# Reciprocal roots taken on one value per token, tokens on partitions, in an eight-core encoder trunk

### What does this kernel compute?

```python
def rms_norm(x, g):                        # before and after every layer, and on the memory
    y = x * lax.rsqrt(jnp.mean(x * x, -1, keepdims=True) + RMS_EPS)
    return y * g
...
def layer_norm(x, g, b):                   # after the convolution
    mean = jnp.mean(x, -1, keepdims=True)
    var = jnp.mean(jnp.square(x - mean), -1, keepdims=True)
    return (x - mean) * lax.rsqrt(var + LN_EPS) * g + b
...
    # RWKV, per direction and head of 64 features
    kk = k * kg
    kk = kk * lax.rsqrt(jnp.maximum(jnp.sum(kk * kk, -1, keepdims=True), 1e-24))
...
    y = wkv[0] + wkv[1]                    # group norm over a head
    mean = jnp.mean(y, -1, keepdims=True)
    var = jnp.mean(jnp.square(y - mean), -1, keepdims=True)
    y = (y - mean) * lax.rsqrt(var + GN_EPS)
```

### What was edited?

The sums are computed with the activations as the stationary operand and one column of ones (or two columns, one for each head) as the moving one, so that tokens lie on partitions and there is one value per token. Scale and epsilon go into ScalarE's square root, which reads PSUM; VectorE takes the reciprocal of a few columns; TensorE spreads the result over the features' partitions by a matmul of the broadcast root with the identity, and the consumers read it from PSUM. The order of steps in the plans is changed along with it. The diff, cut to its core:

```diff
-BEHIND_STEPS = share((GATES_BEHIND[1] - GATES_LATE[1] + 3) * KD, 6)
-
-
-
-PE_PLAN = ({"S0": "p", "S1": "pg", "A2": "g", "A3": "U", "B1": "p", "B2": "p", "B3": "pp", "B4": "pp", "B5": "p",
-            "R0": "p", "U0": "p", "M0": "B", "M1": "Kp"},
+BEHIND_STEPS = share((GATES_BEHIND[1] - GATES_LATE[1] + 3) * KD, 8)
+
+
+
+PE_PLAN = ({"S0": "p", "S1": "pg", "A2": "g", "A3": "g", "A4": "U", "B1": "p", "B2": "p", "B3": "pp", "B4": "pp", "B5": "p",
+            "R0": "p", "U0": "p", "M1": "BKp", "M2": "W"},
            {"S0": "p", "S1": "pU", "B1": "pp", "B2": "pp", "B3": "pp", "B4": "pB", "B5": "K",
-            "R0": "p", "U0": "p", "M1": "p"})
+            "R0": "p", "U0": "p", "M1": "Wp"})
 
 LATE_PAIRS = 2
-LATE_PLAN = ({"S0": "pp", "S1": "pg", "A2": "g", "A3": "U", "A4": "p", "B1": "pp", "B2": "p", "B3": "p",
-              "B4": "pp", "B5": "p", "R0": "p", "U0": "p", "M0": "B", "M1": "Kp", "M3": "p"},
+LATE_PLAN = ({"S0": "pp", "S1": "pg", "A2": "g", "A3": "g", "A4": "Up", "B1": "pp", "B2": "p", "B3": "p",
+              "B4": "pp", "B5": "p", "R0": "p", "U0": "p", "M1": "BKp", "M2": "W", "M3": "p"},
              {"S0": "pp", "S1": "pU", "A4": "p", "B1": "pp", "B2": "p", "B3": "pp", "B4": "pB", "B5": "K",
-              "R0": "p", "U0": "p", "M1": "p", "M3": "p"})
-
-DVE_PLAN = ({"S1": "g", "L2": "g", "L3": "s", "L4": "gs", "L5": "gs", "M0": "g", "M1": "gs", "M2": "gs", "M3": "s"},
-            {"S1": "ss", "L1": "s", "L2": "s", "L3": "s", "L5": "s", "M0": "s", "M1": "s", "M2": "s", "M3": "s"})
-ACT_PLAN = ({"A1": "g", "A3": "gs", "M0": "s", "M3": "s"}, {"S1": "s", "A4": "s", "M1": "s"})
+              "R0": "p", "U0": "p", "M1": "Wp", "M3": "p"})
+
+DVE_PLAN = ({"S1": "g", "L2": "g", "L3": "g", "L4": "gs", "L5": "gs", "M0": "s", "M1": "ss", "M2": "s", "M3": "s"},
+            {"S1": "s", "L1": "s", "L2": "s", "L3": "s", "L5": "s", "M0": "s", "M1": "s", "M2": "s", "M3": "s"})
+ACT_PLAN = ({"A1": "g", "A2": "g", "A4": "s", "M0": "s", "M1": "s"}, {"S1": "ss", "A4": "s", "M0": "s", "M3": "s"})
 
 TAKEN_IN = {"S0": "S1", "S1": "A1", "A1": "A2", "B1": "A2", "B2": "A3", "B3": "A4", "A4": "A5", "B4": "A5", "B5": "M0",
-            "R0": "M0", "U0": "M1", "M0": "M1", "M1": "M2", "M2": "M3"}
-POOL_PLAN = ({1: 1, 2: 1, 4: 1, 5: 3}, {2: 1, 3: 1})
+            "R0": "M0", "U0": "M1", "M1": "M2", "M2": "M3"}
+POOL_PLAN = ({1: 1, 2: 1, 5: 4}, {2: 1, 3: 1})
...
-LAST_STEPS = (8, 14)
-PREPARED = 17
-GN_DONE = 5
+LAST_STEPS = (8, 8, 8)
+PREPARED = 15
+GN_DONE = 3
...
+            def token_sums(bank, src, k):
+
+                rows, parts = by_token(src.shape[-1])
+                for c in range(parts):
+                    ins = mm(ps[0:rows, bank, c:c + 1], src[:, c * rows:(c + 1) * rows], ones[:, 0:1],
+                             start=k == c == 0, stop=k == KD - 1 and c == parts - 1)
+                return ins
+
+            def spread_tokens(bank, heads, w, which=0):
+
+                rows, parts = by_token(w)
+                m = P // heads
+                for c in range(parts):
+                    for h in range(heads):
+                        at = c * heads + h
+                        ins = mm(ps[h * m:(h + 1) * m, bank, c * rows:(c + 1) * rows],
+                                 token_root[0:rows, which, at:at + 1].to_broadcast([rows, m]), ident[0:rows, 0:rows],
+                                 start=True, stop=True)
+                return ins
+
             def sum_steps(q, w):
 
                 if q:
 
-                    pe.wait_ge(ms_taken, q)
+                    pe.wait_ge(root, q)
                 for k in range(KD):
                     pe.wait_ge(sq_ready, 8 * q + k + 1)
-                    mm(ps[:, 6, 0:w], ones, sq[:, k % 2, 0:w], start=k == 0, stop=k == KD - 1).then_inc(sq_used, 1)
+                    token_sums(TAKEN, sq[:, k % 2, 0:w], k).then_inc(sq_used, 1)
                     yield
 
             def sum_squares(q, w):
                 for _ in sum_steps(q, w):
                     pass
+
+            def spread_root(q, w):
+
+                if q:
+                    pe.wait_ge(normed, 8 * q)
+                pe.wait_ge(inverse, q + 1)
+                spread_tokens(SPREAD, 1, w).then_inc(spread, 1)
...
-                        mm(ps[:, 4, 0:w], ones, sq[:, k % 2, 0:w], start=k == 0, stop=k == KD - 1).then_inc(lsq_used, 1)
+                        token_sums(4, sq[:, k % 2, 0:w], k).then_inc(lsq_used, 1)
+                    pe.wait_ge(l_inv, la + 1)
+                    spread_tokens(2, 1, w).then_inc(l_spread, 1)
 
                 pe.wait_ge(cols_taken, num[l, "q", 3, 0] + 1)
                 pe.wait_ge(cols_taken, num[l, "mem", 3, 0] + 1)
+                if kind == 0:
+                    pe.wait_ge(l_kept, la + 1)
...
+                    def head_sums(bank, src):
+
+                        for c in range(N // P):
+                            ins = mm(ps[:, bank, 2 * c:2 * c + 2], src[:, c * P:(c + 1) * P], bones[:, 0:P:64],
+                                     start=True, stop=True)
+                        return ins
...
-                            mm(ps[:, 7, :], bones, tmp[:, :], start=True, stop=True).then_inc(kk_ss, 1)
+                            head_sums(7, tmp).then_inc(kk_ss, 1)
+                            yield
+                            pe.wait_ge(kk_inv, q * 2 + d + 1)
+                            spread_tokens(7, 2, N).then_inc(kk_wide, 1)
...
-                        mm(ps[:, 7, :], bones, g_tmp[:, :], start=True, stop=True).then_inc(g_var, 1)
-
+                        head_sums(7, g_tmp).then_inc(g_var, 1)
+                        yield
+                        pe.wait_ge(g_inv, p + 1)
+                        spread_tokens(7, 2, N, 1).then_inc(g_wide, 1)
...
+                spread_root(out_norm(l), w)
                 if l + 1 < LAYERS:
 
                     keys_values = filler(memory_steps(l + 2) if l < 2 else iter(()))
                     keys_values(3 * KD)
-                    sum_squares(in_norm(l + 1), WIDTH[l + 1] if l + 1 != 2 else N)
-                    keys_values(KD)
+                    next_w = WIDTH[l + 1] if l + 1 != 2 else N
+                    sum_squares(in_norm(l + 1), next_w)
+                    keys_values(KD // 2)
+                    spread_root(in_norm(l + 1), next_w)
+                    keys_values(KD // 2)
...
-                act.wait_ge(ms_taken, q + 1)
-                a_.go(root, f(rstd[:, 0:w], rstd[:, 0:w], ACT.Sqrt))
+                rows, parts = by_token(w)
+                act.wait_ge(sq_used, 8 * q + 8)
+                a_.go(root, f(token_root[0:rows, 0, 0:parts], ps[0:rows, TAKEN, 0:parts], ACT.Sqrt, scale=1.0 / D, bias=eps[0:rows, 0:1]))
...
-                            act.wait_ge(kk_max, q * 2 + d + 1)
-                            a_.do(kk_root, f(tmp[:, :], tmp[:, :], ACT.Sqrt))
+                            act.wait_ge(kk_ss, q * 2 + d + 1)
+                            a_.do(kk_root, f(token_root[:, 0, :], ps[:, 7, 0:8], ACT.Sqrt))
...
-                        act.wait_ge(g_eps, p + 1)
-                        a_.do(g_root, f(g_tmp[:, :], g_tmp[:, :], ACT.Sqrt))
+                        act.wait_ge(g_var, p + 1)
+                        a_.do(g_root, f(token_root[:, 1, :], ps[:, 7, 0:8], ACT.Sqrt, scale=1.0 / 64, bias=eps[:, 2:3]))
...
-                dve.wait_ge(sq_used, 8 * q + 8)
-                v_.do(ms_taken, ve.tensor_scalar(rstd[:, 0:w], ps[:, 6, 0:w], 1.0 / D, RMS_EPS, ALU.mult, ALU.add))
+                rows, parts = by_token(w)
                 dve.wait_ge(root, q + 1)
-                v_.do(inverse, ve.reciprocal(rstd[:, 0:w], rstd[:, 0:w]))
+                v_.go(inverse, ve.reciprocal(token_root[0:rows, 0, 0:parts], token_root[0:rows, 0, 0:parts]))
+                dve.wait_ge(spread, q + 1)
                 if kept is not None:
-                    v_.do(inverse, ve.tensor_tensor(rstd[:, 0:w], rstd[:, 0:w], kept, ALU.mult))
+                    v_.do(kept_done, ve.tensor_tensor(rstd[:, 0:w], ps[:, SPREAD, 0:w], kept, ALU.mult))
...
-                            dve.wait_ge(kk_ss, q * 2 + d + 1)
-                            v_.go(kk_max, ve.tensor_scalar(tmp[:, :], ps[:, 7, :], 1e-24, None, ALU.max))
+                            dve.wait_ge(kk_root, q * 2 + d + 1)
+                            small = token_root[:, 0, :]
+                            v_.do(kk_max, ve.tensor_scalar(small, small, 1e-12, None, ALU.max))
+                            v_.go(kk_inv, ve.reciprocal(small, small))
                             yield
-                            dve.wait_ge(kk_root, q * 2 + d + 1)
-                            v_.do(prepared, ve.reciprocal(tmp[:, :], tmp[:, :]))
-                            v_.do(kk_done, ve.tensor_tensor(kk[:, :], kk[:, :], tmp[:, :], ALU.mult))
+                            dve.wait_ge(kk_wide, q * 2 + d + 1)
+                            v_.do(kk_done, ve.tensor_tensor(kk[:, :], kk[:, :], ps[:, 7, :], ALU.mult))
...
-                        dve.wait_ge(g_var, p + 1)
```

(67 more changed lines are left out.)

### Where does the old version spend its time?

One profiled execution on the slowest core, in us unless ns is written; L12 is line 12 of the kernel. 1 busy time (PEld: TensorE's weight loads), 2 busy tenths in 40 slices (PEclk: granted clock), 3 DMA queues, 4 the chain that ended last, 5 costly groups with the idle time before them and its releaser, 6 DMA issues.

```text
span 1928.2 us, 43905 instructions; the slowest of 8 cores (1913.7 to 1928.2 us)
## 1 busy us (share of the span) xinstructions
PE 1687.8 (88%) x16720; PEld 1118.8 (58%) x16720; DVE 985.7 (51%) x1780; ACT 664.4 (34%) x1454; POOL 468.9 (24%) x441
## 2 busy tenths in 40 slices
PE   7999987989978898888989898989998588877976
PEld 4443435754435666666666565666645566566965
DVE  3299535051145667676766666665338033224642
ACT  2254354223342333333333333332211232212852
POOL 3176402400133323233323242421111001110100
PEclk9998877999989999999999999999999899888987
DMA  5222112223210101000010101000042332223632
GB/s 166 77 77 66 55 33 69 74 82 104 86 58 12 38 2 37 3 27 13 3 37 3 38 3 48 13 24 24 24 129 87 124 102 65 83 71 115 186 119 78
DMA packets 34368, 118.40 MB, mean 61 GB/s; under 512 B 4889, under 2 KB 8601, under 8 KB 33116
## 3 DMA queue, kind: packets, MB, share of 16 engines
q1 hardware_dynamic: 34164, 115.60, 18.9%
HBM read 111.49 MB, written 4.10 MB: 60 GB/s over the span
## 4 chain that ended last, share of the span: by engine, by line
PE 54%; DVE 14%; DMA 11%; issue 9%; ACT 8%; POOL 3%; DVEq 0%; ACTq 0%; SPq 0%; POOLq 0%
PE ps L466 20%; PE ps L795 14%; DMA na_bias<-in_bias 8%; PE ps L541 3%; PE ps L525 3%; DVE sg L1677 3%; DMA ring<-in_w_c 3%; PE ps L569 2%; PE ps L826 2%; POOL na_bm L1365 1%; PE ps L665 1%; PE ps L513 1%; PE ps L558 1%; ACT L1197 1%; PE ps L774 1%
## 5 line engine op out<-in xcount | busy, mean ns | idle before, releaser
L466 PE MATMUL ps<-xn,ring 128*128 128x512 f32 x1168 | 578.8, 638 | 10.9 <-DVE xn L1474 4.8
L466 PEld LDWEIGHTS ps<-xn,ring 128*128 128x128 f32 x1168 | 221.4, 200 | 258.9 <-issue 251.9
L1426 POOL TENSOR_TENSOR lev<-ab,level 128x256 f32<-128x256 f32 x192 | 147.2, 767 | 411.1 <-DVE ab L1731 353.2
L466 PE MATMUL ps<-loc_n,ring 128*128 128x134 f32 x768 | 110.8, 303 | 41.3 <-DMA ring<-in_w_c 37.5
L1230 ACT ACTIVATE prod<-ps 128x256 f32<-128x256 f32 x160 | 60.8, 385 | 206.0 <-PE ps L795 202.5
L466 PEld LDWEIGHTS ps<-loc_n,ring 128*128 128x128 f32 x768 | 103.2, 210 | 48.6 <-issue 47.9
L1746 DVE TENSOR_TENSOR inv_t<-inv_t,ps 128x256 f32<-128x256 f32 x160 | 64.7, 406 | 124.8 <-PE ps L795 123.3
L795 PEld LDWEIGHTS ps<-inv,lev 64*64 64x64 f32 x2560 | 84.3, 134 | 69.1 <-issue 68.0
L1565 DVE SCALAR_TENSOR_TENSOR ps<-z_pad,apar,ps 128x512 f32<-128x512 f32 (+1 forms) x240 | 121.7, 591 | 0.2 <-issue 0.2
L795 PE MATMUL ps<-inv_t,prod 64*64 64x64 f32 x2560 | 97.4, 223 | 22.0 <-ACT prod L1230 21.5
L795 PEld LDWEIGHTS ps<-inv_t,prod 64*64 64x64 f32 x2560 | 86.5, 137 | 42.8 <-issue 42.0
(11 more groups left out here) (212 smaller groups left out, 3080.6 us busy)
## 6 DMA issues: line engine op xcount, KB each, us to landing
ring<-in_w_a SPq DMA_DIRECT2D x56, 512.0 KB, 3.9
ring<-in_w_b SPq DMA_DIRECT2D x37, 512.0 KB, 4.1
ring<-in_w_c SPq DMA_DIRECT2D x36, 512.0 KB, 17.9
ring<-in_w_out SPq DMA_DIRECT2D x16, 640.0 KB, 4.6
ring<-in_w_out SPq DMA_DIRECT2D x20, 512.0 KB, 3.8
ring<-in_w_mem SPq DMA_DIRECT2D x16, 512.0 KB, 3.9
na_bias<-in_bias SPq DMA_DIRECT2D x8, 536.0 KB
xT<-in_x SPq DMA_DIRECT2D x4, 512.0 KB, 9.9
```

The source lines that it names most:

```text
L466: ins = mm(ps[:, n % 2, 0:w], ring[:, n % RING, k * P:(k + 1) * P], src[:, k, 0:w], start=k == 0, stop=k == KD - 1)
L1426: g_.do(q_levels, nc.gpsimd.tensor_tensor(lev[:, d, v % 2, :, :], ab[:, d, :, 0:C], level[:, d, v, :].unsqueeze(1).to_broadcast([P, QUAD, ...
```

### How long did it take before?

| | |
|---|---|
| median of three runs | 1927.05 us |
| the profiled execution: own time, span of its slowest core | 1929.75 us, 1928.2 us |
| spans of the eight cores | 1913.7 to 1928.2 us |
| TensorE matmul busy | 1687.8 us (88%) |
| TensorE weight load busy | 1118.8 us (58%) |
| VectorE busy | 985.7 us (51%) |
| ScalarE busy | 664.4 us (34%) |
| GpSimd busy | 468.9 us (24%) |
| 700 to 1300 us (inside the RWKV layer): TensorE, VectorE busy | 538.6 us, 406.0 us of 600 us |
| chain of waits: TensorE, VectorE, DMA | 54%, 14%, 11% of the span |

### What did the forecast say?

The prediction took TensorE as the bound, with VectorE's queue just behind it. Its terms were 1927 - 40 (waits in the RWKV layer) + 23 (added matmuls) - 8 (norms outside) = 1902, say 1903 us, between 1878 and 1930.

### Faster or slower?

Run time went up by 1.2%.

The kernel got slower: 1948.26 us (median of four runs, 1940.81 to 1967.53) against 1929.53 us (four runs), a ratio on record of 1.0123 with a 95% interval of 1.0064 to 1.0183; the quotient of the two medians is 1.0097. The profiled execution took 1940.81 us, its slowest core 1939.3 us. On core 5, the slowest of before, VectorE's busy time fell from 985.7 to 864.1 us and TensorE's rose from 1687.8 to 1720.9.

A forecast was written before the change was run, and what follows sets the result against it.

The forecast's parts named there:

- the term of 8 us off for the nine norms outside the RWKV layer: Norms outside the RWKV layer: 21.5 us of reciprocals saved, much hidden behind filler matmuls, a spread added each; 8 us off.
- 40 us back from TensorE's waits in the RWKV layer: RWKV layer: VectorE loses about 91 us, but TensorE waits only about 60 us for it; 40 us taken as gain.
- 23 us of added matmuls: TensorE, RWKV layer: sums and spread take 2.0 us for 1.0 of the wide sum, 24 times, some 23 us added.
- some 60 us of waits for VectorE: RWKV layer, 600 to 1400 us: TensorE waits on state, summed outputs, bonus product and smaller waits, the most to be had.
- The rival that the prediction named: TensorE's idle is round-trip latency; added matmuls come on top, reciprocal waits stall its queue, nothing returned; near 1945 us; slower 0.17.
- 24 stalls of most of a microsecond: In the rival, each of 24 new waits for a reciprocal stalls TensorE's in-order queue by most of a microsecond.
- The bound: RWKV layer, roughly 600 to 1400 us: TensorE, about nine tenths busy and in order, with VectorE's queue just behind it.

### Why was the prediction wrong?

Forecast were 1903 us (1878 to 1930), faster; measured were 1948.26 us, 1.0123 of before (1.0064 to 1.0183).

- **The main cause, which the prediction did not have.** The sums over features became matmuls that stream a single column through a freshly loaded 128x128 operand, and while TensorE worked on them its granted clock fell to half or stayed there. In the first norm of x, where the trace has no clock record yet and the records started every 213 ns, eight sums took 13.65 us against 9.47 for the wide ones, and an unchanged projection behind them 8.99 against 7.07. At the passage to layer 1 (from the last residual of one layer to the first normalised input of the next) the granted clock was 1.00 over 413 to 415 us and 0.50 over 418 to 423, the level of 1.2 GHz, although TensorE was busy all of the time between; the records of the sums started every 112 ns at first and every 213 ns then. Streaming 128 columns instead of one, with the same loads, brought the sums of the first norm to 7.95 us, the granted clock of the passage's sums to 1.00 and the kernel from 1.0123 of before to 1.0024 (0.9996 to 1.0053). That gave back 20.7 of the 29.3 us that the start (up to the first gated convolution input) and the two passages had lost. Doing the same in the RWKV layer too gave 0.9954 (0.9929 to 0.9980). The Trainium skill, "TensorE: Matmul & The Clock Gate", Part 1 on the clock gate, says that the clock's level follows how busy the engine has recently been; in this trace the level fell while the engine's busy time was full, so where page and measurement differ the measurement decides. Why the level falls on such matmuls is not shown here; that it goes with the number of columns streamed is.
- **The step that failed first: the term of 8 us off for the nine norms outside the RWKV layer.** It counted the reciprocals saved (21.5 us), much of them hidden behind fillers, and took the new sums for no dearer than the old. With the norms alone put back to the wide form the kernel took 0.9984 of before (0.9959 to 1.0008) instead of 1.0123. So the norms cost about 1.39% (1.0123 / 0.9984), some 27 us, known to about half of that, where 8 us of gain were forecast. By stretches: 8.6 us at the start and 10.0 and 10.7 at the passages into layers 1 and 2, part of which the neighbourhood layer gave back. The saved reciprocal itself was real, 3.35 us to 0.18, but at the passages the sums stood in order behind filler matmuls (projections of the memory's keys and values) and then ran slowly, and the spread waited for fillers again. Issuing the spread ahead of them shortened the passages by 2.3 and 3.6 us, and the kernel took 1.0136 of before (1.0087 to 1.0184), no clear change.
- **The second step that failed: 40 us back from TensorE's waits in the RWKV layer, less 23 us of added matmuls.** The layer gained 1.2 us (758.9 to 757.7), not 17. The 40 were taken out of some 60 us of waits for VectorE; over 600 to 1400 us there were only 49.3, mostly because 9.9 of the 12.2 us of waits for the bonus stand ahead of the layer's body. These 49.3 fell to 18.7, a return of 30.6 us. But TensorE's waits for ScalarE rose by 14.9, from 21.9 to 36.8: ScalarE's exponentials, with a table load of 1.28 us ahead of them, now stand before a copy that the state update needs. All waits together fell by 16.5 us, from 75.6 to 59.1, and TensorE's busy time in the layer rose by 15.3 us, less than the 23 forecast; the two nearly cancel. That TensorE's work lies on the path there was shown by doing the spreads twice: 21.9 us of added busy time made the layer 18.0 us longer. Whether the new order of steps on ScalarE or the root itself raised that wait, and what it costs by itself, was not tried.
- **The clock in the RWKV layer is no part of that.** It was 0.97 before and after. With 128 columns in the layer's sums the layer took 748.3 us, and 751.7 with the norms' sums changed as well, so that 6 to 9 us could be won there; the layer before the change had run at the same level.
- **The rival that the prediction named** was that round trips stall the queue, with nothing returned, at 1945 us. Its time was near by luck. It put the loss in the RWKV layer, which lost nothing, and in the layer's list of waits TensorE never waits for a reciprocal of the new roots. Nor do its terms come to 1945: 23 us of matmuls and 24 stalls of most of a microsecond, some 20, on 1927 give about 1970.
- **The bound was read rightly:** TensorE, nine tenths busy. But a busy share does not say at which clock; the durations of unchanged lines after the new ones do.

### What carries over to other kernels?

Moving a sum so that its result is one value per token shrinks VectorE's work, but look at what TensorE then streams: in this kernel the granted clock fell to half during sums of one column per load, which slowed the unchanged matmuls behind them too, and 128 equal columns with the same loads were faster, 7.95 us against 13.65. When a kernel is bound by TensorE, count work that is taken from another engine only as far as TensorE's waits for that engine, then look for the engine that the waits will move to. To find a lost stretch, set the starts of the same instruction side by side in both timelines before looking at any total.

### What did the runs show of the hardware that had not been expected?

- The granted clock was 0.50 while TensorE was busy for 5.00 of 5.00 us, with weight loads busy for 5.00 of 5.00 too, on one-column matmuls; in the same place with 128 columns it was 1.00, with TensorE busy for 5.00 and the loads for 4.72. Both kernels had the same wait of 1.46 us ahead of these sums.
- Records of a one-column matmul, each with a new load, started every 213 ns at half clock and every 112 ns at full clock, within the same sums. Records of 128 columns with a new load started every 112 ns at full clock as well, so that 127 more columns cost nothing (7.95 us for 64, with the gaps between the eight sums).
- The clock's cost outlasts its cause: after the last one-column sum the 16 filler records took 3.48 us, the next 16 took 1.95.
